# Row sums of the modulation weights in blocks of 512 columns in place of 256, and their places in VectorE's order

### Which function is being tuned?

```python
sh1, sc1, g1, sh2, sc2, g2 = jnp.split(jax.nn.silu(c) @ w_ada[l] + b_ada[l], 6, axis=-1)
h = modulate(rms(x), sh1, sc1).astype(x.dtype)
proj = h @ w_in[l]
...
ya = dsa_attention(...)
qkv = jax.nn.silu(causal_dwconv(jnp.concatenate([q, k, v], -1), conv_w))   # inside gated_deltanet
...
x = x + g1 * (jnp.concatenate([ya, yb], axis=-1) @ w_out[l])
h = modulate(rms(x), sh2, sc2)
y = peer(h, w_query[l], sub_keys[l], u_tab[l], v_tab[l])
x = x + g2 * y
```

### What was edited?

A row unit becomes two slices of `c` by 512 columns where it was four slices by 256. Its transfer keeps its 512 KB, and there are still 32 units. Three units are placed ahead of the query convolution, the others are divided anew over the convolutions, and part 2 of the gates stands behind convolution 1 and ahead of its units, where it stood behind convolution 2 and its units.

```diff
-ROW_W = 2 * P
-UNITS = 4 * (D // ROW_W) * 2
+ROW_W = HALF
+ROW_K = KC // 4
+UNITS = 4 * (D // ROW_W) * (KC // ROW_K)
...
-        row_slots = [r.take(KC // 2, ROW_W) for _ in range(3)]
+        row_slots = [r.take(ROW_K, ROW_W) for _ in range(3)]
...
-            r, block, x = u // 8, u // 2 % 4, u % 2
+            r, block, x = u // 8, u // 4 % 2, u % 4
...
-            for i in range(KC // 2):
-                kc = KC // 2 * x + i
+            for i in range(ROW_K):
+                kc = ROW_K * x + i
                 ins = dve.scalar_tensor_tensor(out=acc, in0=row_slots[u % 3][:, i, :], scalar=c_sb[:, kc:kc + 1],
                                                in1=acc, op0=ALU.mult, op1=ALU.add)
-                if i < KC // 2 - 1:
+                if i < ROW_K - 1:
...
-        UNITS_AT = (6, 11, 16, 20, 24, 28, 32, 32, 32)
+        UNITS_SOON = 3
+        UNITS_AT = (9, 13, 17, 21, 25, 29, 32, 32, 32)
...
             keys_dve(dve, step)
+            for u in range(UNITS_SOON):
+                row_unit_dve(dve, step, u)
             conv_dve(dve, step, QU)
             gates_dve(dve, step, 1)
             queries_ms_dve(dve)
-            for u in range(UNITS_AT[0]):
+            for u in range(UNITS_SOON, UNITS_AT[0]):
                 row_unit_dve(dve, step, u)
             for j in range(QU):
                 if j == 3:
                     keys_join_dve(dve, step)
                 conv_dve(dve, step, j)
+                if j == 1:
+                    gates_dve(dve, step, 2)
                 for u in range(UNITS_AT[j], UNITS_AT[j + 1]):
                     row_unit_dve(dve, step, u)
-                if j == 2:
-                    gates_dve(dve, step, 2)
```

More of the change, by code:

```diff
@@ L2146, in laid_out @@
                     for s in range(STAGES)])
-    rest = by_part(np.asarray(w_ada)[0]).reshape(P, 2, KC // 2, 6, D // ROW_W, ROW_W)[:, :, :, list(ADA_ROWS)]
-    rest = rest.transpose(3, 4, 1, 0, 2, 5).reshape(UNITS, P, KC // 2, ROW_W)
+    rest = by_part(np.asarray(w_ada)[0]).reshape(P, KC // ROW_K, ROW_K, 6, D // ROW_W, ROW_W)[:, :, :, list(ADA_ROWS)]
+    rest = rest.transpose(3, 4, 1, 0, 2, 5).reshape(UNITS, P, ROW_K, ROW_W)
     win = by_part(np.asarray(w_in)[0])
```

### Where does the old version spend its time?

The page is one execution under the profiler, slowest core; times in us unless marked ns, Lnnn a source line. Parts: engine busy times, 40 slices in busy tenths (PEclk is TensorE's granted clock), DMA queues, the critical chain, the costliest instruction groups (busy, mean ns, idle before and its releaser), DMA issues.

```text
span 927.7 us, 9296 instructions; the slowest of 8 cores (916.2 to 927.7 us)
## 1 busy us (share of the span) xinstructions
PE 730.4 (79%) x3114; PEld 461.8 (50%) x3114; DVE 518.0 (56%) x1186; ACT 328.5 (35%) x740; POOL 260.5 (28%) x278
## 2 busy tenths in 40 slices
PE   2589999589788999999999878577575758387576
PEld 1486645245458999897767823222222223132222
DVE  0654589678346666644426386564747474654434
ACT  3423788166763544314423213121211212031111
POOL 5002011101053746520000444334342315242320
PEclk9699999879887999969999978978787969898998
DMA  7985444733050000002035899999999999999994
GB/s 233 334 258 183 158 136 153 245 101 114 0 181 1 24 2 2 1 1 86 7 136 183 285 329 336 337 335 334 336 339 318 336 336 336 331 342 339 329 332 189
DMA packets 41057, 193.81 MB, mean 209 GB/s; under 512 B 5105, under 2 KB 5361, under 8 KB 23601
## 3 DMA queue, kind: packets, MB, share of 16 engines
q0 software_dynamic: 23408, 151.27, 48.5%
q1 hardware_dynamic: 17602, 41.94, 14.0%
HBM read 192.67 MB, written 0.52 MB: 208 GB/s over the span
## 4 chain that ended last, share of the span: by engine, by line
PE 43%; DMA 28%; DVE 18%; ACT 6%; issue 4%; POOL 0%; SPq 0%; POOLq 0%; DVEq 0%; ACTq 0%
DMA arena<-uv_tab,idx 23%; PE pair L1728 10%; PE pair L1248 5%; PE pair L1227 5%; PE pair L1967 4%; DVE own_rows L660 3%; PE pair L1682 3%; PE pair L548 3%; DVE arena L712 3%; DMA arena<-w_rows 3%; DMA arena<-x 2%; PE pair L1550 2%; PE pair L1503 1%; PE pair L1468 1%; PE pair L1279 1%
## 5 line engine op out<-in xcount | busy, mean ns | idle before, releaser
L1728 PE MATMUL pair<-arena,diag 128*128 128x512 f32 x512 | 266.1, 677 | 125.1 <-ACT diag L1758 125.1
L1728 PEld LDWEIGHTS pair<-arena,diag 128*128 128x128 f32 x512 | 107.2, 217 | 283.4 <-ACT diag L1758 163.7
L1837 DVE CUSTOM_DVE_ANT_0 arena<-arena 128x1024 f32<-128x1024 f32 x128 | 155.8, 1224 | 161.1 <-DMA arena<-uv_tab,idx 161.0
L1652 POOL DMA_INDIRECT arena<-uv_tab,idx x126 | 139.0, 1103 | 334.9 <-PE pair L1728 219.3
L1967 PE MATMUL pair<-arena 128*128 128x512 f32 (+1 forms) x368 | 142.8, 547 | 0.0
L1758 ACT ACTIVATE diag<-ident,act 128x128 f32<-128x128 f32 x128 | 45.4, 395 | 200.8 <-DVE act L1824 192.6
L1967 PEld LDWEIGHTS pair<-arena 128*128 128x128 f32 x368 | 65.5, 194 | 70.4 <-issue 70.4
L1165 POOL TENSOR_TENSOR arena<-arena,level 128x512 f32<-128x512 f32 x56 | 71.4, 1297 | 100.7 <-PE pair L1227 55.9
L660 DVE SCALAR_TENSOR_TENSOR own_rows<-arena,c_sb,own_rows 128x256 f32<-128x256 f32 x128 | 62.0, 485 | 12.5 <-DMA arena<-w_rows 8.4
L1227 PE MATMUL pair<-arena 128*128 128x64 f32 x384 | 53.2, 295 | 7.4 <-DVE arena L999 3.7
L1227 PEld LDWEIGHTS pair<-arena 128*128 128x128 f32 x384 | 51.7, 214 | 9.1 <-DVE arena L999 4.5
(11 more groups left out here) (299 smaller groups left out, 901.8 us busy)
## 6 DMA issues: line engine op xcount, KB each, us to landing
arena<-w_rows POOLq DMA_DIRECT2D x32, 512.0 KB, 4.7
arena<-w_in SPq DMA_DIRECT2D x6, 2048.0 KB, 12.5
arena<-w_mod SPq DMA_DIRECT2D x8, 1024.0 KB, 32.6
arena<-w_query SPq DMA_DIRECT2D x4, 2048.0 KB, 8.8
arena<-x SPq DMA_DIRECT2D x2, 2048.0 KB, 16.2
arena<-w_out SPq DMA_DIRECT2D x2, 2048.0 KB, 8.2
arena<-uv_tab,idx POOLq DMA_INDIRECT x126, 26.1
own_rows<-w_first SPq DMA_DIRECT2D x1, 1840.0 KB, 27.9
```

Of the source, the lines that this page charges most:

```text
L1652: pool.indirect_dma_start(out=ring[j % RING], out_offset=None, in_=uv_tab[:, :], in_offset=row).then_inc(row_in[j % RING], 16)
L1728: ins = pe.matmul(bank(hf), diag[j % 4][:, :], uv[:, D + hf * HALF:D + (hf + 1) * HALF], start=(j == 0), stop=(j == NJ - 1))
L1837: dve.tensor_tensor_reduce(out=junk[j % 2], in0=uv[:, 0:D], in1=h2, scale=1.0, scalar=0.0, op0=ALU.mult, op1=ALU.add, accum_out=dots[:, j: ...
```

### What were the times without the change?

| | before |
|---|---|
| time, median of 3 (lowest to highest) | 936.91 us (929.49 to 937.09) |
| span of the profiled execution, slowest core | 927.7 us |
| spans of the 8 cores | 916.2 to 927.7 us |
| PE busy | 730.4 us (79%) |
| DVE busy | 518.0 us (56%) |
| ACT busy | 328.5 us (35%) |
| POOL busy | 260.5 us (28%) |
| row sums on DVE (L660) | 62.0 us, 128 operations |
| row transfers | 32 of 512 KB, median 4.7 us from issue to landing |

### What was predicted before the run?

The prediction took TensorE's projection matmuls to set the pace where the change acts, with VectorE holding them up once. It summed 13.5 + 5 - 1 to about 17.5 us gained and predicted 919 us, range 908 to 930.

### Faster or slower?

New time over old: 0.9681, so faster.

The change made the kernel faster by about 3%: 905.05 us median (904.31 us lowest) where the kernel before took 936.34 us beside it, a ratio of 0.9681 with a 95% interval of 0.9637 to 0.9725, so 26 to 34 us.

The account below looks back on a forecast made before the run.

Parts of the forecast that it names:

- 13 to 14 of the 14.8 us: TensorE's wait ahead of its column sums, for ScalarE's squares of the convolved keys: 13 to 14 us of it gained.
- VectorE holds TensorE up once: Where the change acts, TensorE's projection matmuls set the pace; VectorE causes one gap, 14.8 us before the column sums.
- the difference of the gates being computed sooner: Directly behind the second convolution, some 30 us earlier in VectorE's order, so ScalarE, which waited 20.1 us, should find it ready.
- the cheaper row sums mostly slack: Row sums on VectorE fall from 62.0 to 48.1 us, most of it slack while TensorE leads.
- a lower clock: Strongest way to a slower kernel: early units delay the query convolution, TensorE's denser work gets a lower clock; about 942 us.
- Five us were counted for the last row sums: Behind the sixth convolution, three units of 1.50 us replace four of 1.94; ScalarE's 7.0 us wait lies on the path.
- One us was taken back for them: VectorE's 8.4 us of waits for row transfers may grow, since a block drains three slots sooner; 1 us back.
- The row sums were put at 48.1 us: 64 operations of 512 columns replace 128 of 256, at 0.752 and 0.485 us each: 62.0 to 48.1 us.

### Why was the prediction right in direction, and wrong in size and in one step?

**The main cause.** VectorE ran behind in its own queue, because its row units stood ahead of work that ScalarE and then TensorE waited for. The measure here is the stretch from the last addition to the scores on VectorE to the first product of the delta rule on TensorE, as a mean of the 8 cores: 173.5 us before and 150.0 us after. The new places of the units and of the gates alone, with operations still of 256 columns, brought it to 153.75 us, and the wider operations brought the rest. Of the three, the places of the units weigh most in the pairs that were run. They saved 11.1 us where the gates had been moved already and the columns were 256 (164.8 to 153.75 us), and 12.1 us where the gates had not been moved and the columns were 512 (162.8 to 150.7 us). The gates' move saved 8.7 us by itself and 0.7 us on top of all the rest; the width saved 10.7 us by itself and 3.7 us on top. Width and gates together, with the units in their old places, were not run, so how near these two would come to the change is open.

**The hole on TensorE.** The prediction said that 13 to 14 of the 14.8 us in which TensorE waited for the squared keys would go. That held: all of it went. It also said that VectorE holds TensorE up once. There were two holes: the second, 5.5 us, stood behind the sum of the last rows.

**What closes the hole.** The prediction put it down to the difference of the gates being computed sooner, and called the cheaper row sums mostly slack. This step failed. With the gates moved alone the first hole shrank to between 0 and 4.2 us, but ScalarE then waited 6.1 to 11.7 us for the joining of the keys, which stood behind the same units, and on six of the cores the later hole grew from 5.5 to between 7.8 and 9.5 us; the stretch fell by 8.7 us and not by 13 to 14. With all the rest and the gates left where they were the stretch was 150.7 us. So the move was not enough by itself and hardly needed with the rest. The row sums were no slack: the wider operations alone shortened the stretch by 10.7 us, and putting the three early units back behind the query convolution lengthened it to 157.5 us, because the squares of the first feature then came 3.2 to 5.6 us late. That the first hole came out nearly as forecast, for a cause that does not carry it, is luck in part.

**The term that was missing from the sum.** The sum took holes at their length, and this is the largest part of the miss on the profiled cores. Behind the hole of 14.8 us the kernel before ran 16 column sums in 3.57 us in place of 1.84 and 32 matmuls in 16.09 us in place of 13.98, at a granted clock of 0.81, and it did so again behind the hole of 5.5 us. Together this is 6.8 us that went with the holes and stood at nothing in the sum. The prediction mentioned a lower clock only as something that denser work might be given; the rows show the opposite, as the denser run of projections was granted 1.00 on all cores from 120 to 204 us.

**The sixth convolution.** Five us were counted for the last row sums. The prediction's own figures for them, four units of 1.94 us against three of 1.50 us, give 3.3 us, and no row gave it the rest. TensorE's wait there fell by 3.6 us (5.5 to 1.9 us), ScalarE's for the last sum from 7.0 to 3.4 us, and TensorE's next wait grew by 0.5 us: 3.1 us in place of 5. That the slow work behind the hole lifts the gain there over five is luck.

**The row transfers.** One us was taken back for them. VectorE's waits for them did grow, from 8.3 to 10.8 us as a mean of the cores, but TensorE had no hole in that run of projections, so it cost nothing there. With the wider operations at the old places they were 12.6 us.

**The sum again.** On the profiled cores the forecast of 13.5 + 5 - 1 = 17.5 us stands against 14.8 (the first hole) + 6.8 (slow work) + 3.1 (the last row sums and the next wait) = 24.7 us.

**The cost of the wider operations.** The row sums were put at 48.1 us, and 48.1 us it was (751 ns each), as the two rows of before had it. The Trainium skill, "VectorE: DVE Perf Modes", section "The TRN2 errata — SBUF-src ops pay a fixed extra latency per instruction", says that a fixed cost comes with each instruction and a large tile pays it once; here 256 columns take 485 ns, 512 take 752 and 1024, in the additions to the scores, 1285, which agrees.

**From 23.5 us of stretch to 31 us of time.** The time is that of the slowest core. The profiled execution of before was the fastest of its four (929.49 us, the others 935.76 to 937.09 us), and its slowest core lay only 3.9 us over the median of the cores. In seven executions of before, timed beside the runs of the change's parts, the slowest core lay 5.9 to 13.9 us over the median of the cores, 9.2 us as their median; in five executions of the change it lay 1.0 to 5.0 us over it. The lowest clock granted to a core in those executions of before was 0.873 to 0.894, in those of the change 0.904 to 0.907. This spread, about 5 us, was in no term of the sum, and with the 23.5 us it comes to 29 us. That the holes cause the spread is not shown: no profile was taken of an execution of before in which a core lagged so far, and kernels with a hole and slow work behind it also had small distances (3.8 and 7.8 us with the gates moved alone, 4.4 and 7.6 us with the width alone, 1.2 and 6.8 us without the early units). In the kernel with the new places and 256 columns one did (908.1 us, the others 893.5 to 900.9); it had a hole of 4.4 us and slow work behind it, but it also had a granted clock of 0.85 where another core had 0.94 from 275 to 430 us, in the delta rule, and that is not explained. The cause of the spread stays open.

### What carries over to other kernels?

When work without a deadline shares an in-order queue with work that others wait for, find where the queue is idle and put the first units there, and look at every item behind the units and not only at the one on which the trace shows the wait: take that one away and the next shows it. Here the item moved alone gave 8.7 of 23.5 us. Price a hole on TensorE as its length plus what the rows show of slow work right behind it; short holes of 2 to 3 us cost here more in what followed than in waiting. And when the metric is the slowest core, compare its distance from the median core in both kernels.

### What did the runs show of the hardware?

- How much slow work follows hardly depends on how long the hole was. Behind the hole ahead of the column sums, the 16 column sums took up to 3.6 us in place of 1.84 and the next 32 matmuls up to 17.0 us in place of 13.98. Over 27 such holes of 2.3 to 16.1 us (all cores of the kernel before, of the width alone and of the change without the early units, and three cores of the two runs on the gates, without the two cores whose matmuls ran slower throughout) the two together cost 3.15 to 4.7 us more than at 1.00: 1.73 + 2.11 us behind 14.77 us, 1.73 + 2.71 behind 6.49, 1.73 + 2.82 behind 3.24, 1.73 + 1.70 behind 2.29.
- Shorter holes cost less or nothing. Behind 1.2 to 1.5 us (three cores with the gates moved alone) it was 1.8 us, behind 0.6 us (three cores of the change without the gates' move) 0.1 us. The same hole can go either way: the second hole of the change is 1.91 us on each of its 8 cores, and the work behind it ran at full speed on three of them and took 1.7 to 1.8 us more on the other five. The stretches are 149.2 to 149.3 us on the three and 150.4 to 150.5 us on the five.
- A third slot does not hide a transfer of 512 KB when a unit takes 1.54 us: with the width alone the fourth unit of each burst waited, 1.52, 1.56, 0.88 and 2.42 us in the four bursts ahead of the gates, for transfers whose median from issue to landing is 5.1 us after the change and 4.7 us before.
